# GpSimd's low parts of the weights in four operations of 256 columns instead of one of 1024

## The diff under test

The subtraction that writes the low part of a unit is issued as four subtractions of 256 columns each, one after the other. The semaphore w_split is raised by the last of them, as it was by the single one. The rounding operation and everything on the other engines are unchanged.

```diff
@@ -413,8 +413,10 @@
                 w = W[:, u % RING, :]
                 pool.tensor_scalar(WH[:, u % RING, :], w, 1.0, 1.0, ALU.mult, ALU.mult).then_inc(sems["w_round"], 1)
                 pool.wait_ge(sems["w_round"], u + 1)
-                pool.tensor_tensor(WL[:, u % RING, :], w, WH[:, u % RING, :].bitcast(F32), ALU.subtract)\
-                    .then_inc(sems["w_split"], 1)
+                for c in range(4):
+                    part = slice(c * 256, c * 256 + 256)
+                    low = pool.tensor_tensor(WL[:, u % RING, part], w[:, part], WH[:, u % RING, part].bitcast(F32), ALU.subtract)
+                low.then_inc(sems["w_split"], 1)
```

## The computation

```python
def squared_relu_mlp(n, w_up, w_down):
    return jnp.square(jax.nn.relu(n @ w_up)) @ w_down

def second_block(x, ...):
    for layer in range(DEPTH_2):
        n = rmsnorm(h, g_mix[layer])
        if layer % 2 == 0:
            h = h + mixer_ab(n, pos, ...)
        else:
            h = h + mixer_c(n, ...)
        h = h + squared_relu_mlp(rmsnorm(h, g_ffn[layer]), w_up[layer], w_down[layer])
    return h
```

```python
        score = jnp.where((key_pos < limit)[None, None, :], score, -jnp.inf)
        _, idx = lax.top_k(score, topk)
```

## Where the time went without the edit

| | before |
|---|---|
| median of 3 runs | 2284.56 us (2277.87 to 2287.79) |
| profiled execution | 2287.52 us, span 2285.7 us |
| PE busy | 2145.9 us, 94% |
| DVE busy | 1048.1 us, 46% |
| ACT busy | 598.3 us, 26% |
| POOL busy | 1157.7 us, 51%, 660 instructions |
| mean granted clock of PE | 0.983 |
| chain that ended last | PE 83%, DVE 12%, ACT 2%, issue 2% |

### One profiled run, no edit

One profiled execution on the slowest core, in us unless ns is written; L12 is line 12 of the kernel. 1 busy time (PEld: TensorE's weight loads), 2 busy tenths in 40 slices (PEclk: granted clock), 3 DMA queues, 4 the chain that ended last, 5 costly groups with the idle time before them and its releaser, 6 DMA issues.

```text
span 2285.7 us, 31731 instructions
## 1 busy us (share of the span) xinstructions
PE 2145.9 (94%) x13158; PEld 1735.1 (76%) x13158; DVE 1048.1 (46%) x1452; ACT 598.3 (26%) x1185; POOL 1157.7 (51%) x660
## 2 busy tenths in 40 slices
PE   5998779899999999998987999999999979999999
PEld 4775678778888888776666888888877768888887
DVE  5687545523442042348997633033237664420420
ACT  2234434113320021113224421011135452210210
POOL 4652002763566666653332466666654425666664
PEclk9999999999999999999999999999999999999999
DMA  4321002321233333321111233333322212333333
GB/s 174 93 74 38 3 22 59 100 92 47 86 99 97 97 96 98 94 81 47 56 56 37 65 92 101 92 102 92 101 74 65 57 45 84 92 100 93 101 92 101
DMA packets 49658, 182.58 MB, mean 80 GB/s; under 512 B 5504, under 2 KB 5632, under 8 KB 49280
## 3 DMA queue, kind: packets, MB, share of 16 engines
q1 hardware_dynamic: 49248, 179.10, 25.8%
q10 hardware_dynamic: 288, 1.77, 0.2%
HBM read 178.75 MB, written 2.10 MB: 79 GB/s over the span
## 4 chain that ended last, share of the span: by engine, by line
PE 83%; DVE 12%; ACT 2%; issue 2%; DMA 0%; SPq 0%; ACTq 0%; DVEq 0%
PE PB L1631 23%; PE PB L1632 23%; PE PB L1634 22%; PE PB L1595 10%; DVE AR L911 5%; ACT AR L425 2%; PE PB L1703 2%; PE PB L1598 2%; DVE AR L914 1%; DVE AR L1397 1%; DVE SM L1394 1%; DVE HN L914 1%; PE PB L1613 1%; DVE AR L1440 0%; DVE HN_r L911 0%
## 5 line engine op out<-in xcount | busy, mean ns | idle before, releaser
L1632 PE MATMUL PB<-AR_r,WL 128*128 128x512 f32 (+1 forms) x2496 | 957.7, 385 | 0.0
L414 POOL TENSOR_SCALAR WH<-W 128x1024 fp32r<-128x1024 f32 x328 | 359.7, 1097 | 1083.3 <-DMA W<-weights_in 1067.2
L416 POOL TENSOR_TENSOR WL<-W,WH 128x1024 fp32r<-128x1024 f32 x328 | 798.5, 2434 | 27.4
L1634 PE MATMUL PB<-AR_r,WH 128*128 128x512 f32 (+1 forms) x2496 | 603.7, 384 | 0.0
L1632 PEld LDWEIGHTS PB<-AR_r,WL 128*128 128x128 f32 x2496 | 471.3, 189 | 97.0 <-issue 5.0
L1634 PEld LDWEIGHTS PB<-AR_r,WH 128*128 128x128 f32 x2496 | 461.5, 188 | 92.5
L1631 PE MATMUL PB<-AR_r,WH 128*128 128x512 f32 (+1 forms) x1296 | 488.9, 381 | 0.0
L1631 PE MATMUL PB<-HN_r,WH 128*128 128x512 f32 x1200 | 482.0, 402 | 0.1
L425 ACT ACTIVATE AR<-AR 128x512 f32<-128x512 f32 (+4 forms) x278 | 161.0, 615 | 757.2 <-DVE AR L914 672.1
L1595 PE MATMUL PB<-AR 64*64 64x64 f32 (+5 forms) x4736 | 259.6, 254 | 46.4 <-DVE AR L911 16.2
L911 DVE TENSOR_TENSOR H<-H,PB 128x512 f32<-128x512 f32 x80 | 55.0, 688 | 539.5 <-PE PB L1634 524.3
(11 more groups left out here) (114 smaller groups left out, 1147.0 us busy)
## 6 DMA issues: line engine op xcount, KB each, us to landing
W<-weights_in SPq DMA_DIRECT2D x328, 512.0 KB, 3.6
C<-constants_in SPq DMA_DIRECT2D x1, 2784.0 KB, 16.4
H<-x_in SPq DMA_DIRECT2D x4, 512.0 KB, 6.6
h_out<-H SPq DMA_DIRECT2D x8, 256.0 KB, 4.5
AR<-mem_in ACTq DMA_DIRECT2D x1, 1024.0 KB, 4.8
V<-vectors_in ACTq DMA_DIRECT2D x1, 703.0 KB, 4.5
C<-constants_in SPq DMA_DIRECT2D x1, 68.0 KB, 3.2
```

The lines of the kernel that those rows point to most:

```text
L414: pool.tensor_scalar(WH[:, u % RING, :], w, 1.0, 1.0, ALU.mult, ALU.mult).then_inc(sems["w_round"], 1)
L416: pool.tensor_tensor(WL[:, u % RING, :], w, WH[:, u % RING, :].bitcast(F32), ALU.subtract)\
L1632: pe.matmul(out, ll, rh, start=False, stop=False)
L1634: ins = pe.matmul(out, lhs(k)[0], rhs(k)[0], start=False, stop=stop and k == KT - 1)
```

## Forecast, written ahead of the run

TensorE was taken to bound the kernel nearly everywhere; of 40 plus perhaps 10 us waiting on the chain, half (25 us) is saved, a quarter of that filled, leaving about 18: 2284.6 - 18 = 2267 us, 8 in 10 between 2248 and 2284.

## On the chip

Change in run time: -1.1%.

| | before | after |
|---|---|---|
| median, same chip | 2280.47 us (5 runs) | 2258.54 us (5 runs, 2251.85 to 2263.66) |
| ratio | | 0.989, 95% interval 0.987 to 0.9911 |
| profiled execution, span | 2287.52, 2285.7 us | 2258.54, 2256.7 us |
| DVE busy | 1048.1 us | 911.4 us |
| POOL busy | 1157.7 us, 660 instructions | 1422.8 us, 1644 instructions |

The change makes the kernel 1.1% faster, 21.9 us by the medians. The two traces lie 29 us apart, since the profiled execution of before is 7 us slower than its median.

The account below looks back on a forecast made before the run.

Parts of the forecast that it names:

- Exclusion, not shared bandwidth: VectorE operations reading both operands from SBUF do not run during GpSimd's low-part operation; AR<-AR averages 1063 ns against 690 undisturbed.
- GpSimd's longer work is hidden: Three added starts a unit cost GpSimd some tenths of a us, hidden in its 1083 us idle before rounding.
- Half of the waiting on the chain is saved: Of 40 us waiting at line 911 and perhaps 10 at lines 914, 918 and 1555, 25 us is saved.
- A run of four or more VectorE operations gains nothing: In back-to-back VectorE operations each may meet its own quarter; an isolated collision costs 0.3 instead of 1.2 us.
- A quarter of the saving is filled by TensorE: A quarter of the 25 us saved is filled by interleaved TensorE work, leaving about 18 us.
- Other side: GpSimd's pieces follow each other without a gap for VectorE: Queued quarters run back to back, so VectorE waits 2.7 instead of 2.4 us: 2288 us; no separate chance given.

## Afterwards

### Why the prediction was right

It said 2267 us; the kernel takes 2258.5 us against 2280.5 us, so 18 us of gain were forecast and 21.9 us measured. The direction and the mechanism held. That the two numbers lie so close is partly luck: two terms of the sum were off in opposite directions, and part of the gain goes with a higher clock, for which the sum had no term.

**The main cause.** GpSimd's operation on SBUF shuts out VectorE's operations that read both operands from SBUF. In pieces of 256 columns it lets VectorE in after about 0.4 to 0.5 us, where a whole low part held an operation up for 1.6 us in the pair that the prediction read and for 2.2 us at the longest. That is worth time only where the chain runs through VectorE: with the split for the 136 units outside the MLPs alone, the kernel took 2258.5 us, the same as with all 328; with the split for the 192 MLP units alone, 2279.7 us, ratio 0.9999 (0.9983 to 1.0014).

**Exclusion, not shared bandwidth: held, and wider than thought.** The prediction read it from one pair of lines: a VectorE operation of 2.29 us that ended 0.55 us after GpSimd's, beside a neighbour of 0.69 us. The Trainium skill, "SBUF — State Buffer", section "Who interferes with whom", says that VectorE with two SBUF inputs contends with a GpSimd instruction that reads SBUF; its section "Summary: rules for kernel authors" says that the second of the two to issue is fully blocked until the first finishes. The traces agree, for GpSimd's one-input operations too: with the subtraction replaced by two of them, VectorE's operations of 0.69 us took 1.27 and 1.42 us beside operations of 1.06 us, and GpSimd's next took 1.37 us. VectorE's operations with one operand in PSUM did not wait: the 80 of H<-H,PB took 688 ns in the mean before and after.

**GpSimd's longer work is hidden: held.** Four quarters take 2.8 us where VectorE does not work beside them, against 2.4 us for the whole, and some 3.3 us in many units with VectorE at work; TensorE's product matmuls waited for a low part just 0.8 us in all behind the first unit. But the margin is finite. From 430 to 470 us GpSimd is now busy 39.25 of 40 us, and with the rounding done twice instead (1.1 us more a unit) the kernel took 2335.6 us, 2.4% slower, with GpSimd itself on the chain there. Why the added work of the split stayed harmless while that of the second rounding did not was not tested step by step.

**Half of the waiting on the chain is saved: the waiting was read from an average over the wrong operations.** The prediction took the 1063 ns mean of AR<-AR against 690 ns as the waiting on the chain, 40 us, and half of it as saved. (The group also holds 12 operations of 1024 columns that take 1.22 us undisturbed, so even as a mean the waiting is a little less.) That mean is now 1065 ns, but it mixes stages. In the first stage with long VectorE work, up to 175.7 us, the mean of the 49 operations of 128x512 fell from 1289 to 996 ns; between 412.9 and 1072.4 us, mostly beside a full TensorE, that of 40 such operations rose from 778 to 1112 ns. Over the kernel the median rose from 691 to 1214 ns: many more operations now wait, each for less. The sum also left out other operations: in the top-k stage the eight AR<-AR,C operations went from 1603 to 710 ns, 7.1 us in all; the stage became 8 us shorter, and VectorE's busy time in it 7.5 us (144.7 to 137.2 us). On the chain, line 911's part fell by 40 us and not by 20.

**A run of four or more VectorE operations gains nothing: held for each low part, failed for the run.** The 24 operations that run without a pause from 146.2 us took 27.22 us before, and take 24.18 us now (start us, duration us; before, then after):

```profile
146.19 27.22 DVE L911 TENSOR_TENSOR AR<-AR 128x512 f32<-128x512 f32 x24 [2.74 <-ACT AR L425]
153.20 2.73 POOL L416 TENSOR_TENSOR WL<-W,WH 128x1024 fp32r<-128x1024 f32 x1
158.68 2.73 POOL L416 TENSOR_TENSOR WL<-W,WH 128x1024 fp32r<-128x1024 f32 x1
164.15 2.66 POOL L416 TENSOR_TENSOR WL<-W,WH 128x1024 fp32r<-128x1024 f32 x1
169.56 2.71 POOL L416 TENSOR_TENSOR WL<-W,WH 128x1024 fp32r<-128x1024 f32 x1
```

```profile
144.50 24.18 DVE L913 TENSOR_TENSOR AR<-AR 128x512 f32<-128x512 f32 x24 [2.74 <-ACT AR L427]
151.60 4.49 POOL L418 TENSOR_TENSOR WL<-W,WH 128x256 fp32r<-128x256 f32 x4
157.64 4.49 POOL L418 TENSOR_TENSOR WL<-W,WH 128x256 fp32r<-128x256 f32 x4
163.67 4.45 POOL L418 TENSOR_TENSOR WL<-W,WH 128x256 fp32r<-128x256 f32 x4
```

One low part costs VectorE about as much as before: one wait of 2.2 us then, four of 0.53 us now. But GpSimd is held up in turn and starts a low part every 6.0 us instead of every 5.5 us, and three of them fall into the run instead of four. With the split for the MLP units alone the run took 27.19 us, for the others alone 24.40 us. So in this stretch the slower pace of GpSimd is part of the gain, as far as these traces show; the prediction did not count that.

**A quarter of the saving is filled by TensorE: too low.** Line 911's part of the chain fell from 5.4% to 3.7%, that is from 123 to 83 us, or 40 us. The three matmul lines of the products went from 67.5% to 69.9%, from 1543 to 1577 us. So most of what VectorE gave up on the chain was replaced by product work: 34 of 40 us, not a quarter. Twice the saving and a far larger filling is how the sum came out near the measured gain. These shares come from one trace each, and the two traces lie 29 us apart.

**The granted clock: not in the sum.** The mean granted clock of TensorE was 0.983 in the profiled execution before and is 0.989 after; worked out from these means and the two levels, that is some 78 us at the lower level before and 50 us after. Executions of the unchanged kernel, run beside the experiments, spread with it: 2273 to 2278 us at 0.986 to 0.988, 2280 to 2289 us at 0.981 to 0.984. At 0.986 and 0.987 the changed kernel took 2263.7 and 2260.9 us, the unchanged one 2273 to 2278 us, some 14 us more. So about 14 of the 22 us are there at equal clock, and the rest goes with the higher clock (0.986 to 0.992). TensorE also idles less, 124 us instead of 140 us; whether the shorter waits are what keeps the clock up was not tested.

**Other side: GpSimd's pieces follow each other without a gap for VectorE. Did not happen.** The two engines take turns, one operation each: in the run of 24, four quarters stretched from 2.8 to 4.49 us because a VectorE operation ran between each two.

**What stays open.** Halves gave a ratio of 0.9983 (0.9965 to 1.0), and quarters 0.989. The lines show why halves do little: two VectorE operations in a row each met a half, 1.34 + 1.66 us, no less than the 2.29 + 0.69 us beside a whole operation, while quarters hold each up by 0.42 us. The run of 24 operations likewise took 27.24 us with halves, with four low parts in it as before, against 24.18 us with quarters. That this accounts for all of the difference is argued from such lines and was not tested by itself. The two one-input operations, 2263.6 us, cannot be set against the halves by length alone, since they also shut VectorE out for less in total (0.6 to 0.7 us each, against 1.0 us a half).

### What to carry to other kernels

When two engines exclude each other by whole operations, the length of the off-chain engine's operation sets how long the on-chain one waits; cut it, but count how many operations of the waiting engine come in a row, because each piece can hold up another one: two in a row met two halves and saved nothing (1.34 + 1.66 us against 2.29 + 0.69 us). Weigh a saved wait by the stage it lies in: here 76 us of VectorE's time in the MLPs were worth nothing, and 45 us elsewhere were worth 22. Check that the engine that pays for the pieces still keeps up in the stage where its consumer is fastest.

### What was not expected of the hardware

- One-input operations of GpSimd on SBUF shut VectorE out as well: a second rounding of 1.1 us a unit raised VectorE's busy time by 158 us (1048 to 1206 us).
- The two engines alternate even when both have work queued: in a long VectorE run four quarters took 4.49 us, 1.12 us for each turn of one quarter and one VectorE operation. That slows GpSimd so much that fewer of its low parts meet the run.
- Not only operations with two tiles from SBUF are held up. In the top-k stage two TENSOR_SCALAR AR<-AR,SM of 128x384 took 1882 ns in the mean before and 417 ns after.
- A quarter is recorded at 738 ns in the median, yet in the pair shown it holds VectorE up by only 0.42 us (1.11 - 0.69), and a turn of 1.12 us leaves it 0.43 us beside an operation of 0.69 us. Its recorded length is more than the time for which it excludes.
- Of three cuts of the same low part, one of 1024, two of 512 and four of 256 columns, the middle one is worth a third of the last at most (0.9983, down to 0.9965, against 0.989).
